# Splitting h for the gate product while the PLE tiles run

**Profile.** One profiled execution on the slowest core, in us unless ns is written; L12 is line 12 of the kernel. 1 busy time (PEld: TensorE's weight loads), 2 busy tenths in 40 slices (PEclk: granted clock), 3 DMA queues, 4 the chain that ended last, 5 costly groups with the idle time before them and its releaser, 6 DMA issues.

```text
span 2441.5 us, 58796 instructions
## 1 busy us (share of the span) xinstructions
PE 2346.2 (96%) x21280; PEld 2201.1 (90%) x21280; DVE 1604.1 (66%) x3203; ACT 1260.5 (52%) x2201; POOL 1762.6 (72%) x2236
## 2 busy tenths in 40 slices
PE   5899999999999999999998989999999999999997
PEld 5799999999999999989998978989998999899897
DVE  7667666666666676661217466988898889712374
ACT  4555555555555555543335446555555555433443
POOL 5466566565555555558887968988898889789896
PEclk9999999999999999999999989999999999999998
DMA  5444444444444444436443445766576656554433
GB/s 200 149 156 148 155 155 148 151 142 148 144 155 147 148 143 143 146 114 222 155 164 134 163 152 204 239 202 202 189 240 212 198 193 229 189 182 155 155 136 123
DMA packets 126772, 410.84 MB, mean 168 GB/s; under 512 B 21344, under 2 KB 37984, under 8 KB 122112
## 3 DMA queue, kind: packets, MB, share of 16 engines
q1 hardware_dynamic: 80784, 294.49, 35.3%
q10 hardware_dynamic: 45936, 115.64, 14.0%
HBM read 363.47 MB, written 46.61 MB: 168 GB/s over the span
## 4 chain that ended last, share of the span: by engine, by line
PE 53%; POOL 32%; issue 10%; DVE 3%; ACT 1%; POOLq 0%; DMA 0%; DVEq 0%; ACTq 0%
POOL wl L335 32%; PE psj L358 14%; PE psj L359 12%; PE psj L360 12%; PE psA L393 2%; PE psC L393 2%; PE psE L393 2%; PE psD L504 1%; PE psA L569 1%; PE psC L519 1%; DVE xl L1398 1%; PE psA L382 1%; PE psE L535 0%; PE psE L387 0%; PE psC L387 0%
## 5 line engine op out<-in xcount | busy, mean ns | idle before, releaser
L335 POOL TENSOR_TENSOR wl<-ring,wh 128x256 fp32r<-128x256 f32 x2232 | 1762.4, 822 | 656.2 <-ACT wh L806 651.8
L358 PE MATMUL psj<-xh,wh 128*128 128x288 f32 x4400 | 1358.0, 309 | 37.2 <-DVE xl L1413 17.0
L359 PE MATMUL psj<-xl,wh 128*128 128x288 f32 x4400 | 1305.1, 297 | 0.0
L360 PE MATMUL psj<-xh,wl 128*128 128x288 f32 x4400 | 1300.3, 296 | 0.0
L358 PEld LDWEIGHTS psj<-xh,wh 128*128 128x128 f32 x4400 | 831.4, 189 | 90.9 <-issue 52.7
L806 ACT ACTIVATE wh<-ring 128x1024 fp32r<-128x1024 f32 x558 | 586.1, 1059 | 596.1 <-PE psj L360 556.9
L359 PEld LDWEIGHTS psj<-xl,wh 128*128 128x128 f32 x4400 | 834.2, 190 | 1.9
L360 PEld LDWEIGHTS psj<-xh,wl 128*128 128x128 f32 x4400 | 835.0, 190 | 0.0
L887 ACT ACTIVATE arena<-psj 128x256 f32<-128x256 f32 x112 | 42.8, 383 | 206.7 <-PE psj L360 200.5
L1768 DVE TENSOR_TENSOR h<-h,psj 128x288 f32 x32 | 14.5, 454 | 154.9 <-PE psj L360 154.9
L1839 DVE SCALAR_TENSOR_TENSOR arena<-arena 128x256 f32<-128x256 f32 x144 | 111.3, 799 | 3.4
(11 more groups left out here) (345 smaller groups left out, 2935.5 us busy)
## 6 DMA issues: line engine op xcount, KB each, us to landing
ring<-weights_d SPq DMA_DIRECT2D x558, 512.0 KB, 3.3
h<-gstate_d ACTq DMA_DIRECT2D x16, 1024.0 KB, 6.3
gst_s_d<-h ACTq DMA_DIRECT2D x16, 1024.0 KB, 3.9
h<-sstate_d ACTq DMA_DIRECT2D x32, 512.0 KB, 5.6
sst_s_d<-h ACTq DMA_DIRECT2D x32, 512.0 KB, 4.1
arena<-g_rows_d ACTq DMA_DIRECT2D x16, 864.0 KB, 6.0
arena<-s_rows_d ACTq DMA_DIRECT2D x8, 1152.0 KB, 8.7
h_spill_d<-h ACTq DMA_DIRECT2D x2, 2304.0 KB, 7.2
```

What stands on the lines that cost most here:

```text
L335: ins = pool.tensor_tensor(wl[:, s, n:n + 2], ring[:, s, n:n + 2], wh[:, s, n:n + 2].bitcast(F32), ALU.subtract)
L358: pe.matmul(out, w_h, xh[:, kt, :], start=(kt == 0), stop=False)
L359: pe.matmul(out, w_h, xl[:, kt, :], start=False, stop=False)
L360: mm = pe.matmul(out, w_l, xh[:, kt, :], start=False, stop=(kt == KT - 1))
```

**Old kernel.**

| what | value |
|---|---|
| time, median of 3 (lowest to highest) | 2442.74 us (2442.17 to 2444.59) |
| the profiled execution, its span | 2443.26 us, 2441.5 us |
| busy: TensorE, its weight loads, VectorE, ScalarE, GpSimd | 96%, 90%, 66%, 52%, 72% |
| chain that ended last: TensorE, GpSimd, issue, VectorE, ScalarE | 53%, 32%, 10%, 3%, 1% |
| PLE tiles, high x high matmuls (L663) | 64 of them, 311 ns each |
| layer 1: first sigmoid of the gate (ScalarE) starts | 1326.94 us |
| layer 1: ScalarE's next two `wh` start | 1327.25 us |
| layer 1: GpSimd's `wl` made from those starts | 1328.38 us |

**Reference program.**

```python
def ple_add(h, p_i, w_proj, w_gate, norm_w):
    e = rmsnorm(p_i @ w_proj, norm_w)
    gate = jax.nn.sigmoid((h @ w_gate).astype(jnp.float32))
    return h + (e * gate).astype(h.dtype)
```

**Modification.** In `ple`, the high parts of p go to the last two places of `xh` (and the low parts to those of `xl`) instead of the first two. ScalarE rounds blocks 0 to 13 of `h` while the PLE tiles run, blocks 14 and 15 behind them, and puts the squares of the PLE output behind the rounding. VectorE makes one low part of `h` after every second copy of a PLE tile, the other eight behind the last copy, and the pairwise adds of the squares behind those. The weights' `upper` calls are spread among these. `e_sum` stands behind the seventh eighth of the second gate tile instead of the fifth.

```diff
--- before.py
+++ after.py
@@ -375,7 +375,7 @@
                     project(0, 0, t0 + 1, e)
                 for e in range(4, 8):
                     project(0, 0, t0 + 1, e)
-                    if e == 4 and late is not None:
+                    if e == 6 and late is not None:
                         late()
 
             def col_sum(out, rhs, start=True, stop=True):
@@ -660,9 +660,10 @@
                         if i == 0:
                             pe.wait_ge(xl_ready, xp + kt + 1)
                         at = (2 * i + kt) % 8
-                        pe.matmul(out, wh[:, hc % 4, at, :], xh[:, kt, :], start=(kt == 0), stop=False)
-                        pe.matmul(out, wh[:, hc % 4, at, :], xl[:, kt, :], start=False, stop=False)
-                        mm = pe.matmul(out, wl[:, hc % 4, at, :], xh[:, kt, :], start=False, stop=(kt == PLE_K - 1))
+                        x = KT - PLE_K + kt
+                        pe.matmul(out, wh[:, hc % 4, at, :], xh[:, x, :], start=(kt == 0), stop=False)
+                        pe.matmul(out, wh[:, hc % 4, at, :], xl[:, x, :], start=False, stop=False)
+                        mm = pe.matmul(out, wl[:, hc % 4, at, :], xh[:, x, :], start=False, stop=(kt == PLE_K - 1))
                     if i % 4 != 3:
                         mm.then_inc(S("e_done"), 1)
                     else:
@@ -1123,16 +1124,34 @@
             def ple(tp, te, es, hq, hbase, td, end):
 
                 act.wait_ge(S("p_in"), 16 + es)
-                split_x(lambda kt: dp[:, kt, :], PLE_K, tp)
+                act.wait_ge(half_done, 2 * tp)
+                for kt in range(PLE_K):
+                    act.activation(xh[:, KT - PLE_K + kt, :], dp[:, kt, :], ACT.Copy).then_inc(xh_ready, 1)
                 ahead(0, 0, tp + 1)
-                for i in range(KT):
-                    if i == 7:
-                        ahead(0, 0, te)
-                    if i == 13:
-                        upper(0, 0, 2 * te + 2)
+
+                def square_out(i):
                     act.wait_ge(took_dve, td + i + 1)
                     act.activation(eq[:, i, :], eb[:, i, :], ACT.Square).then_inc(S("esq"), 1)
 
+                def round_h(kt):
+                    act.activation(xh[:, kt, :], h[:, kt, :], ACT.Copy).then_inc(xh_ready, 1)
+
+                act.wait_ge(took_dve, td)
+                for kt in range(KT - PLE_K):
+                    round_h(kt)
+                    if kt in (5, 9, 13):
+                        upper(0, 0, 2 * te + (kt - 5) // 4)
+                for i in range(3):
+                    square_out(i)
+                upper(0, 0, 2 * te + 3)
+                for kt in range(KT - PLE_K, KT):
+                    round_h(kt)
+                for i in range(3, 10):
+                    square_out(i)
+                upper(0, 0, 2 * te + 4)
+                for i in range(10, KT):
+                    square_out(i)
+                upper(0, 0, 2 * te + 5)
 
                 def gate(i, k):
                     act.wait_ge(half_done, i * 4 + 2 * (te + k) + 2)
@@ -1146,9 +1165,6 @@
                     act.activation(dSQ[:, k % 2, :] if k else dAC, h[:, (i * 2 + k), :], ACT.Square) \
                         .then_inc(S("hsq"), 1)
 
-                act.wait_ge(took_dve, td)
-                split_x(lambda kt: h[:, kt, :], KT, te, second=True)
-                ahead(0, 0, te + 2)
                 act.wait_ge(S("ess"), hq // KT)
                 act.activation(dRE, psB[:, 0:T], ACT.Sqrt, bias=eps_c, scale=1.0 / D_MODEL) \
                     .then_inc(S("e_root"), 1)
@@ -1770,19 +1786,31 @@
                 do.leave(KT // 2)
 
             def ple(tp, te, xp, xe, td, layer, hq):
-                lower_x(lambda kt: dp[:, kt, :], PLE_K, xp)
+
+                def lower_h(kt):
+                    dve.wait_ge(xh_ready, xe + kt + 1)
+                    dve.tensor_tensor(xl[:, kt, :], h[:, kt, :], xh[:, kt, :].bitcast(F32), ALU.subtract) \
+                        .then_inc(xl_ready, 1)
+
+                for kt in range(PLE_K):
+                    dve.wait_ge(xh_ready, xp + kt + 1)
+                    x = KT - PLE_K + kt
+                    dve.tensor_tensor(xl[:, x, :], dp[:, kt, :], xh[:, x, :].bitcast(F32), ALU.subtract) \
+                        .then_inc(xl_ready, 1)
                 for i in range(KT):
                     if i % 4 == 3:
                         dve.wait_ge(half_done, 2 * tp + i // 4 + 1)
                     else:
                         dve.wait_ge(S("e_done"), layer * 12 + i - i // 4 + 1)
                     dve.tensor_copy(eb[:, i, :], psj[(tp + i) % 2][:, 0:T]).then_inc(took_dve, 1)
-                    if i % 2 == 0 and i:
-                        dve.wait_ge(S("esq"), layer * KT + i)
-                        dve.tensor_tensor(eq[:, i - 2, :], eq[:, i - 2, :], eq[:, i - 1, :], ALU.add)
-                dve.wait_ge(S("esq"), layer * KT + KT)
-                do.link(dve.tensor_tensor(eq[:, KT - 2, :], eq[:, KT - 2, :], eq[:, KT - 1, :], ALU.add))
-                lower_x(lambda kt: h[:, kt, :], KT, xe)
+                    if i % 2:
+                        lower_h(i // 2)
+                for kt in range(KT // 2, KT):
+                    lower_h(kt)
+                for i in range(2, KT + 1, 2):
+                    dve.wait_ge(S("esq"), layer * KT + i)
+                    ins = dve.tensor_tensor(eq[:, i - 2, :], eq[:, i - 2, :], eq[:, i - 1, :], ALU.add)
+                do.link(ins)
                 do.link(dve.tensor_tensor(eq[:, 0:KT:4, :], eq[:, 0:KT:4, :], eq[:, 2:KT:4, :], ALU.add))
                 do.link(dve.tensor_tensor(eq[:, 0:KT:8, :], eq[:, 0:KT:8, :], eq[:, 4:KT:8, :], ALU.add))
                 dve.tensor_tensor(eq[:, 0, :], eq[:, 0, :], eq[:, 8, :], ALU.add).then_inc(S("eac"), 1)
```

**Forecast.** The prediction took VectorE's chain to the sum of squares as the bound. The 0.51 us wait, 0.9 us and perhaps a few tenths gave about 1.6 us a layer, 3.2 us off 2442.74: 2439.4 us, range 2434.5 to 2443.5.

**Effect.** The kernel needs nearly the same time, 0.22% more.

The changed kernel takes 2448.44 us (median of 14 runs, 2446.47 to 2450.79) against 2442.68 us before (14 runs, 2442.17 to 2445.51). The ratio is 1.0022, with a 95% interval of 1.0014 to 1.0031: slower by 3.4 to 7.6 us. The profiled execution has a span of 2446.8 us, 5.3 us more than before.

A forecast was written before the change was run, and what follows sets the result against it.

The forecast's parts named there:

- the sum of squares, not the first two gate tiles, sets the end: Gate product: the next gate tile waits for the sigmoid, root and sum of squares on VectorE; earlier tiles do not set the end.
- the two tiles would then be multiplied about 5 us earlier: First two gate tiles: removing the 3.4 us wait and most likely the slow stretch behind it brings them about 5 us forward.
- 0.9 us and perhaps a few tenths come off in the PLE tiles: PLE tiles: TensorE's 0.9 us wait for a copy stuck behind an add goes, perhaps a few tenths more.
- seventeen operations behind the last copy stay seventeen: VectorE's chain to the sum: seventeen operations before and after, then the same three folds; only the 0.51 us wait comes off.
- TensorE would wait some 2 us ahead of the sum: Ahead of the sum of squares: TensorE gets there early and waits some 2 us.
- the clock might fall there: At the new wait ahead of the sum: the clock drops as behind the old wait; part of the 2447 us slower case.
- the way to the other side: Slower case: clock drop ahead of the sum plus delayed PLE copies, 2 us a layer lost, 2447 us; slower by over 0.2%: 0.12.
- low parts that delay the copies in the PLE tiles: PLE tiles: VectorE's low parts hold up copies; with the clock drop, 2 us a layer lost.
- The sum: Total of the forecast gains: about 1.6 us a layer, 3.2 us in two layers, out of 2442.74 us.

**Why the prediction was wrong.**

The main cause: the gate's third tile waits, through the sigmoid and the root, for the sum of squares of the PLE output; the change moved TensorE's work ahead of that sum, but the sum itself came no earlier (32.44 us after the start of the step instead of 32.02 us), because VectorE's low parts and adds, now beside a GpSimd without pauses, took 0.86 us each instead of 0.64 us. TensorE, now early, stood still for 4.8 us and got half its clock for the next matmuls. With 30 unused matmuls put into that wait the clock stayed full, and the step was 1.7 us shorter in each layer, 0.4 to 0.5 us longer than in the kernel before. With the sum's chain made shorter, by leaving out eight adds or by leaving out three quarters of GpSimd's work beside it, the wait was gone, and the whole kernel took 2435.98 and 2435.55 us, where the changed kernel takes 2448.44 us; the kernel before took 2443.6 us beside the two shortened ones and 2442.68 us beside the changed kernel.

Point by point:

- **That the sum of squares, not the first two gate tiles, sets the end: right.** The 3.4 us wait ahead of the gate product went down to 0.6 us, TensorE ran those two tiles without a stop up to the sum, and the time did not fall. Taking the eight adds out moved the kernel by 12.5 us (2448.44 to 2435.98; the ratio to the kernel before from 1.0022 to 0.9969). That the two tiles would then be multiplied about 5 us earlier was right in size too: once the sum came early, in the kernels that leave out adds or GpSimd's work, the step took 121.0 us against 125.7 us before.
- **That 0.9 us and perhaps a few tenths come off in the PLE tiles: right, and a little low.** VectorE's last copy starts 14.88 us after the add into h instead of 16.49 us, 1.6 us earlier.
- **That seventeen operations behind the last copy stay seventeen and so cost the same, less 0.51 us: the step that failed.** The count was right, the price was not. Carried over from before, the chain would have taken 15.0 us from the last copy to the folded squares; it took 17.6 us. Low parts and adds cost 0.86 us each where the price before was 0.64 us, which is 17 x 0.22 = 3.7 us; the three folds took 2.6 instead of 3.7 us, because GpSimd had run out of work by then; 3.7 - 1.1 = 2.6 us. The price depends on GpSimd: with a quarter of its work the same instructions took 0.44 us. The old 0.64 us was a mean over 10.2 us in which GpSimd stood still for 3.2 us; a low part came about every 0.37 us in its pauses and every 0.92 us beside it. Of those 3.2 us, 2.36 us came from ScalarE, which rounded eight blocks of h before the weights that GpSimd waited for, and 0.80 us from a slot that TensorE had not freed. The change itself took these pauses away, by moving the rounding of h forward, spreading the rounding of the weights and letting TensorE run early; which of the three counted most was not tried. GpSimd then worked through, and VectorE paid.
- **That TensorE would wait some 2 us ahead of the sum: too small, 4.8 us**, by the 2.6 us above.
- **That the clock might fall there: it was named as the way to the other side, with 2 us a layer and 2447 us, and a time slower by over 0.2% was given 12%; it is what happened.** By the time from the folded squares to the root (1.42 instead of 0.85 us) and from the root to the last sigmoid (94.06 instead of 92.87 us) it cost 0.57 + 1.19 = 1.76 us in layer 1, and the filled wait gave 1.74 us back. The other half of that sentence, low parts that delay the copies in the PLE tiles, hardly came about: TensorE waited 0.3 us for such a copy, where it had waited 0.9 us for one behind an add.
- **The sum.** Forecast were -1.6 us a layer (which gives 2439.5 us, not the 2439.4 us stated); the step measured +2.18 and +2.21 us. The chain accounts for 2.0 of the difference (a gain of 1.6 us turned into a loss of 0.42 us), the clock for the other 1.8 us.

The Trainium skill has the rule that was missed, in "SBUF — State Buffer", section "SBUF: two separate sides": VectorE and GpSimd share one pair of SBUF ports, it is held by one of them for a whole instruction, and among the instructions of VectorE that need it, against a GpSimd instruction that reads SBUF, are those with two inputs in SBUF. The trace agrees: the low parts and adds, with two inputs in SBUF, took 0.86 us beside a GpSimd that worked through and 0.44 us beside one that mostly stood still, while the copies out of PSUM took 0.46 us in both.

What stays open: the two steps explain 4.4 us of the 5.76 us between the medians. The stretch between them, whose code is the same, took 880.7 us before and 880.2 to 884.2 us in the five later traces. Most of the spread lies ahead of the Mamba loop, from the gate's last sigmoid to the loop's first pass: 92.7 us before, 93.6 us in the changed kernel, 95.2 us with the filled wait, and TensorE's waits for GpSimd's low weights there are 4.3, 4.8 and 6.1 us. The loop itself spreads less: a pass takes either about 79.5 or about 80.2 us, in changing order, and from its first pass to its eighth it is 557.9 us before and 558.7 us after, which is 0.8 of the 1.7 us between these two traces. Whether the change has a part in either was not tried, and one trace of each kernel does not show how far the stretch varies. The spread is the likely reason that the filled wait, worth 3.4 us in the two steps, showed only 1.3 us in the median; that is not shown.

**What to carry to other kernels.**

Follow what the next stage waits for back to its last input before work is moved ahead of it: freeing one engine is worth nothing if the chain that it then waits for keeps its length. Do not price instructions that share a port with another engine by their mean of before; a change that lets the other engine start earlier takes away the pauses that made the mean, so use the price beside a busy neighbour, read from a stretch where it works through. And a wait that moves is not the same wait: ask what follows it, since the matmuls behind a stop can run at half the clock, as they did here behind stops of 3.4 and 4.8 us.

**What was not expected of the hardware.**

- VectorE's 128x288 instructions with two SBUF inputs and GpSimd's 128x256 ones took turns: behind the last copy one of each came about every 0.92 us, and fifteen of VectorE's seventeen were recorded at 0.97 to 1.00 us. In the PLE tiles of the same trace, where a low part stands between copies, only the first two took 0.94 us and the other five 0.45 to 0.55 us, though GpSimd worked through there as well. There the cost fell on GpSimd: its instructions beside these low parts took 0.95 us, those beside copies 0.74 us. Nor were the turns strict: with a quarter of GpSimd's work left, one of its instructions was recorded at 1.92 us while VectorE's adds beside it kept to about 0.45 us.
- The clock did not come back with the first matmul. TensorE stopped at 1319.2 us and began again at 1324.05 us; the granted clock was 0.50 from the slice from 1322 us to the one from 1330 us, with the sum, six matmuls and another wait of 1.0 us in between. With the sum put back behind the fifth eighth of the second gate tile, where TensorE did not wait a second time, it was full again in the slice from 1329 us, though the stop was 6.4 us long. Waits of 0.9 and 1.6 us close together, as in the kernel with the filled wait, left it at 1.00.
